# Layer 0's output projection inside its last attention group, added to x by an accumulating DMA

**Profile.** One profiled execution on the slowest core, in us unless ns is written; L12 is line 12 of the kernel. 1 busy time (PEld: TensorE's weight loads), 2 busy tenths in 40 slices (PEclk: granted clock), 3 DMA queues, 4 the chain that ended last, 5 costly groups with the idle time before them and its releaser, 6 DMA issues.

```text
span 3541.4 us, 86936 instructions; the slowest of 8 cores (3515.1 to 3541.4 us)
## 1 busy us (share of the span) xinstructions
PE 2815.4 (79%) x23832; PEld 1560.6 (44%) x23832; DVE 2307.9 (65%) x3911; ACT 2090.0 (59%) x4491; POOL 2128.7 (60%) x2666
## 2 busy tenths in 40 slices
PE   4888888878888888868788888886977777777768
PEld 2555555544333333324455555554533333333323
DVE  5555555535888888875555555553567878778783
ACT  4677776655666666643566666665455656556540
POOL 6555555413888888883555455542167878778870
PEclk9999999998888888859999999998987788768957
DMA  6311221136766676659322222221777778775755
GB/s 156 61 41 38 42 49 40 36 112 150 138 129 133 132 132 132 125 116 268 91 47 47 47 48 46 39 45 20 231 133 117 112 120 142 110 113 102 129 103 193
DMA packets 837806, 359.88 MB, mean 102 GB/s; under 512 B 646928, under 2 KB 811408, under 8 KB 837344
## 3 DMA queue, kind: packets, MB, share of 16 engines
q1 hardware_dynamic: 654432, 228.22, 30.7%
q0 software_dynamic: 103488, 58.72, 13.1%
q10 hardware_dynamic: 79424, 67.39, 6.4%
HBM read 171.25 MB, written 101.06 MB: 77 GB/s over the span
## 4 chain that ended last, share of the span: by engine, by line
PE 40%; issue 15%; DVE 15%; POOL 13%; DMA 8%; ACT 6%; SPq 1%; DVEq 1%; ACTq 1%; POOLq 0%
POOL sb_work L1372 10%; PE ps L489 9%; DVE sb_work L1186 8%; PE ps L628 6%; PE ps L460 6%; DMA sb_work<-sb_work 5%; PE ps L595 4%; PE ps L682 4%; PE ps L541 3%; DVE sb_work L1155 2%; PE ps L706 2%; ACT sb_work L906 2%; PE ps L547 2%; PE ps L718 2%; ACT ps L935 1%
## 5 line engine op out<-in xcount | busy, mean ns | idle before, releaser
L1372 POOL TENSOR_TENSOR sb_work<-sb_work 128x896 bf16<-128x896 f32 (+9 forms) x816 | 1123.4, 1388 | 252.8 <-DVE sb_work L1186 157.5
L1186 DVE TENSOR_TENSOR_SCAN sb_work<-ps,sb_cf 128x640 f32<-128x640 f32 (+8 forms) x528 | 809.2, 1567 | 231.3 <-ACT ps L935 126.0
L935 ACT ACTIVATE ps<-ps 128x896 f32<-128x896 f32 (+9 forms) x816 | 607.5, 758 | 386.0 <-PE ps L682 343.6
L906 ACT ACTIVATE sb_work<-ps,sb_cf 128x512 bf16<-128x512 f32 (+1 forms) x1024 | 661.5, 664 | 225.7 <-PE ps L595 220.7
L489 PE MATMUL ps<-sb_wi,sb_hT 128*128 128x512 bf16 (+1 forms) x2112 | 645.2, 396 | 27.8 <-DVE sb_qk L1076 24.9
L1186 DVE TENSOR_TENSOR_SCAN sb_work<-ps,sb_work,sb_cf 128x640 f32<-128x640 f32 (+5 forms) x288 | 522.3, 1853 | 62.1 <-ACT ps L935 38.6
L682 PE MATMUL ps<-sb_kT,sb_q 64*128 64x512 bf16 (+3 forms) x1392 | 433.5, 404 | 127.2 <-DVE sb_work L1186 116.2
L628 PE MATMUL ps<-sb_Vb,sb_work 128*128 128x129 bf16 x4352 | 467.5, 227 | 81.6 <-ACT sb_work L906 51.8
L628 PEld LDWEIGHTS ps<-sb_Vb,sb_work 128*128 128x128 bf16 x4352 | 326.5, 101 | 396.7 <-issue 254.0
L595 PE MATMUL ps<-sb_q,sb_kT 128*128 128x128 bf16 x4352 | 449.5, 226 | 0.0
L541 PE MATMUL ps<-sb_wi,sb_hT 128*128 128x256 bf16 (+1 forms) x2112 | 299.5, 291 | 46.8 <-ACT sb_kf L866 24.6
(11 more groups left out here) (99 smaller groups left out, 3621.3 us busy)
## 6 DMA issues: line engine op xcount, KB each, us to landing
sb_work<-xp SPq DMA_DIRECT2D x64, 512.0 KB, 6.5
sb_wi<-win POOLq DMA_DIRECT2D x32, 1024.0 KB, 10.6
k0p<-sb_stg SPq DMA_DIRECT2D x128, 128.0 KB, 1.9
v0p<-sb_stg SPq DMA_DIRECT2D x128, 128.0 KB, 2.0
x1p<-sb_work ACTq DMA_DIRECT2D x32, 512.0 KB, 3.9
k1p<-sb_stg ACTq DMA_DIRECT2D x128, 128.0 KB, 2.3
v1p<-sb_stg ACTq DMA_DIRECT2D x128, 128.0 KB, 2.9
sb_work<-x1p SPq DMA_DIRECT2D x32, 512.0 KB, 5.9
```

The source lines that it names most:

```text
L906: ins = act.activation(out=o_, in_=i_, func=AF.Exp, bias=cf[:, F_BT + g * 16 + x["d"]:F_BT + g * 16 + x["d"] + 1])
L935: act.activation(out=z, in_=z, func=AF.Sigmoid, scale=-0.125).then_inc(sem["act_sg"], 1)
L1186: dve.tensor_tensor_scan(out=WW[:nq, h, cc:cc + wd][:, ::-1], data0=z[:, ::-1], data1=m_, initial=1.0 if x["first"] else WW[:nq, h, cc + w ...
L1372: pool.tensor_tensor(out=a16[n % NA][:nq, 0:wd], in0=WW[:nq, h, cc + 1:cc + wd + 1], in1=WW[:nq, h, cc:cc + wd], op=ALU.subtract).then_inc ...
```

**Timings so far.**

- median of 3 runs: 3545.02 us (3537.1 to 3558.65)
- profiled execution: 3543.05 us, span 3541.4 us
- TensorE busy: 2815.4 us (79%)
- VectorE busy: 2307.9 us (65%)
- ScalarE busy: 2090.0 us (59%)
- GpSimd busy: 2128.7 us (60%)
- output product L460, all phases: 1056 matmuls, 255.1 us

**Computes.**

```python
def diff_layer(x, norm_g, w_in, q_norm, k_norm, ..., w_out, layer, past_k=None, past_v=None):
    h = rms_norm(x, norm_g)
    q, k, v, gate = jnp.split(h @ w_in, [D_A, 2 * D_A, 3 * D_A], axis=-1)
    ...
    o = sweep_query_blocks(core, q, k, v)
    o = rms_norm(o, subln_g) * (1.0 - lam_init)
    y = (o.reshape(b, s, D_A).astype(x.dtype) * jax.nn.silu(gate)) @ w_out
    return x + y, k.reshape(b, s, H_A, 2 * DH_A), v
```

**Modification.** In the last group of layer 0, between attention steps, TensorE makes the output product of a tile in two halves of 8 matmuls, two steps apart, as soon as the tile's rows are turned; by the schedule these are tiles 0 to 13. ScalarE copies each half from PSUM into one of two buffers, which lie in the staging buffers of the k and v outputs, and GpSimd issues a DMA that adds the buffer to x1 in DRAM. x was copied there before, DRAM to DRAM, behind group 1's stores. At the boundary only the tiles that are left are made in the old way, and every tile of layer 1's input is loaded from x1. The code has the same weaving for layer 1, with an empty schedule.

```diff
         Vc = sb("Vc", [128, 16, 129], BF16)
-        stg = [sb("stg%d" % i, [128, 2, 256], F32) for i in range(NST)]
+        stage = sb("stage", [128, NST, 2, 256], F32)
+        stg = [stage[:, i] for i in range(NST)]
+        yb = [stage[:, 2 * i:2 * i + 2].rearrange("p a b c -> p (a b c)") for i in range(2)]
...
             return seq
+
+        def woven0(si):
+
+            J, out, last = len(steps0(si)), {}, 0
+            ready = {x: i + 3 for i, kind, g, x in turns0(si) if kind == "o" and g == NG - 1}
+            for t in range(16):
+                at = max(ready[t], last + 2)
+                if at + 2 >= NG * J:
+                    break
+                out[at], out[at + 2] = (t, 0), (t, 1)
+                last = at + 2
+            return out
+
+        def woven1(si):
...
+        def woven(ph):
+            return {} if PHASES[ph][1] else woven0(PHASES[ph][0])
+
+        def rest(ph):
+            done = {t for t, _ in woven(ph).values()}
+            return [t for t in range(tiles(PHASES[ph][0])) if t not in done]
 
...
@@ -426,36 +473,44 @@
 
         def edge(ph):
 
-            out = PHASES[ph - 1] if ph else None
-            norm = PHASES[ph] if ph < 4 else None
-            return out, norm, bool(out and norm and out[0] == norm[0])
+            return rest(ph - 1) if ph else [], PHASES[ph] if ph < 4 else None
+
+        def ring(ph):
+
+            out, norm = edge(ph)
+            order = []
+            for s in range(max(len(out), tiles(norm[0]) if norm else 0)):
+                if s < len(out):
+                    order.append(("o", out[s]))
+                if norm and s < tiles(norm[0]):
+                    order.append(("n", s))
+            return order
 
         def ring_x(ph, which, t):
...
         def tensor_program(pe):
+            def half_product(ph, t, hf, bank):
+                for g in range(NG):
+                    ins = pe.matmul(PS[:, bank, :], oT[:, g, t * 128:(t + 1) * 128], wo[:, g, hf * 512:(hf + 1) * 512], start=g == 0,
+                                    stop=g == 7)
+                ins.then_inc(sem["pe_w"], 1)
+                C.up("pe_w", (ph, t, hf))
+
...
-                out, norm, same = edge(ph)
+                out, norm = edge(ph)
                 for s in range(edge_slots(ph)):
-                    if out and s < tiles(out[0]):
-                        if s == 0:
-                            pe.wait_ge(sem["d_wo"], C("d_wo", ph - 1))
-                        out_product(ph, s)
+                    if s < len(out):
+                        out_product(ph, out[s], out[s - 1] if s else None)
                     if norm and 0 <= s - 2 < tiles(norm[0]):
                         turn_h(ph, s - 2)
                     if norm and norm[1] == 0:
...
@@ -663,6 +717,19 @@
                             fill0(ph, si, g, t, 2 * m, 2 * m + 2)
                     if i < NG * J:
                         values0(ph, si, i, st, J)
+                    if i in outs:
+                        t, hf = outs[i]
+                        r = 2 * t + hf
+                        if r == 0:
+                            pe.wait_ge(sem["d_wo"], C("d_wo", ph))
+                        if r >= 2:
+                            pe.wait_ge(sem["act_w"], C("act_w", (ph, t - 1, hf)))
+                        else:
+                            w2, t2 = ph * NG + NG - 1, tiles(si) - 2 + (r + tiles(si)) % 2
+                            pe.wait_ge(sem["act_v"], C("act_v", (w2, t2)))
+                            pe.wait_ge(sem["dve_qb"], C("dve_qb", (w2, t2)))
+                        pe.wait_ge(sem["dve_t0"], C("dve_t0", (ph, "o", NG - 1, t)))
+                        half_product(ph, t, hf, BK_P0 + r % 2)
 
             def scores1(ph, si, n, us):
                 g, x = n // len(us), us[n % len(us)]
...
         def scalar_program(act):
+            def empty_y(ph, t, hf, bank):
+                act.wait_ge(sem["pe_w"], C("pe_w", (ph, t, hf)))
+                if t == 0 and hf == 0:
+                    uses = sum(1 for w in STG_W.values() if w < (ph + 1) * NG)
+                    for k in range(uses - NST, uses):
+                        act.wait_ge(*stored(k))
+                        act.wait_ge(*k_cast(k))
+                        act.wait_ge(*v_cast(k))
+                if t >= 2 and hf == 0:
+                    act.wait_ge(sem["d_y%d" % (t % 2)], C("d_y%d" % (t % 2), (ph, t - 2)))
+                act.activation(out=yb[t % 2][:, hf * 512:(hf + 1) * 512], in_=PS[:, bank, :], func=AF.Copy).then_inc(sem["act_w"], 1)
+                C.up("act_w", (ph, t, hf))
+
...
@@ -926,6 +1015,9 @@
                         C.up("act_os", (ph, n))
                     for g, t in tile[i]:
                         from_tile0(ph, si, g, t)
+                    if i - 1 in outs:
+                        t, hf = outs[i - 1]
+                        empty_y(ph, t, hf, BK_P0 + hf)
 
             def sigmoid1(ph, n, us):
                 x = us[n % len(us)]
...
+            def add_y(ph, t):
+
+                si, layer = PHASES[ph]
+                if t == 0:
+                    pool.wait_ge(sem["d_xc"], copied(ph))
+                pool.wait_ge(sem["act_w"], C("act_w", (ph, t, 1)))
+                pool.dma_start(out=xout(si, layer, t), in_=yb[t % 2], accum_op=ALU.add).then_inc(sem["d_y%d" % (t % 2)], 16)
+                C.up("d_y%d" % (t % 2), (ph, t), 16)
 
...
@@ -1340,6 +1448,8 @@
                         roots_qk0(ph, si, g, t)
                     for g, p in cast[i]:
                         casts0(ph, si, g, p)
+                    if i - 2 in outs and outs[i - 2][1]:
+                        add_y(ph, outs[i - 2][0])
                     if i in last:
                         g = last[i][0]
                         if g + 1 < NG:
...
@@ -1418,17 +1531,23 @@
 
 
         def sync_program(sp):
-            def load_x(ph, which, t):
-
-                out, norm, same = edge(ph)
-                si, layer = out if which == "o" else norm
-                k, slot = ring_x(ph, which, t)
+            def load_x(ph, k):
+
+                which, t = ring(ph)[k]
+                si, layer = PHASES[ph - 1] if which == "o" else PHASES[ph]
+                slot = k % NX
                 if k >= NX:
-                    was, t2 = ring_was(ph, k - NX)
+                    was, t2 = ring(ph)[k - NX]
                     if was == "o":
                         sp.wait_ge(sem["d_xst%d" % slot], C("d_xst%d" % slot, (ph, k - NX)))
-                    if was == "n" or same:
+                    else:
                         sp.wait_ge(sem["dve_hn"], C("dve_hn", (ph, t2)))
+                if which == "n" and layer:
+                    if t in edge(ph)[0]:
+                        k2, slot2 = ring_x(ph, "o", t)
+                        sp.wait_ge(sem["d_xst%d" % slot2], C("d_xst%d" % slot2, (ph, k2)))
+                    else:
+                        sp.wait_ge(sem["d_y%d" % (t % 2)], C("d_y%d" % (t % 2), (ph - 1, t)))
                 sp.dma_start(out=xt[slot][:span(t), :], in_=xin(si, layer, t)).then_inc(sem["d_x%d" % slot], 16)
                 C.up("d_x%d" % slot, (ph, k), 16)
 
...
                                 turn_k1(ph, si, g, u[1])
 
             def boundary(ph):
-                out, norm, same = edge(ph)
+                out, norm = edge(ph)
                 if norm:
                     sp.dma_start(out=gtile, in_=gtd[norm[1]][:, :]).then_inc(sem["d_g"], 16)
                     C.up("d_g", ph, 16)
-                ahead = NX if same or not (out and norm) else 2
-                for t in range(ahead):
-                    if out:
-                        load_x(ph, "o", t)
-                    if norm and not same:
-                        load_x(ph, "n", t)
+                total, k = len(ring(ph)), 0
                 for s in range(edge_slots(ph)):
-                    if out and s + ahead < tiles(out[0]):
-                        load_x(ph, "o", s + ahead)
-                    if norm and not same and s + ahead < tiles(norm[0]):
-                        load_x(ph, "n", s + ahead)
+                    passed = min(s, len(out)) + (min(s, tiles(norm[0])) if norm else 0)
+                    while k < min(total, passed + NX):
+                        load_x(ph, k)
+                        k += 1
                     if norm is None:
                         continue
...
@@ -1536,11 +1650,15 @@
                     for g in range(1, NG):
                         for p in range(len(pairs_of(si))):
                             pair_out(ph, si, g, p)
+                        if g == 1:
+                            for t in range(len(woven(ph)) // 2):
+                                sp.dma_start(out=xout(si, 0, t), in_=xin(si, 0, t)).then_inc(sem["d_xc"], 16)
                 meet(sp, 2 * ph + 2)
             for i in range(NST):
                 sp.wait_ge(*stored(len(STG) - NST + (i - len(STG)) % NST))
             for i in range(NX):
```

(114 more changed lines are left out.)

2 lines of the change are left out of this document (removed).

**Outcome.** Change in run time: +1.6%.

The changed kernel takes 3645.38 us in the median of all its runs, 3593.43 to 3612.44 us in the undisturbed ones, against 3545.86 us before: a ratio of 1.0162, 95% interval 1.011 to 1.0213, so slower by 1.6%. (The median is that high because two of the runs had one die at a lower granted clock; the ratio leaves those out.) The forecast was 3541 us, 3500 to 3582.

A forecast was written before the change was run, and what follows sets the result against it. It took TensorE to pace the boundary before and ScalarE the changed one, at 66 to 72 us. Last groups and boundaries summed to 2 x (28 - 30) = -4 us, giving 3541 us, range 3500 to 3582.

The forecast's parts named there:

- the two stretches: In each batch half, the last group of layer 0 and the boundary behind it, the places the change touches.
- Three terms of the sum: Last group about +28 us, boundary about 30 us saved, copies of x at no cost; in all 2 x (28 - 30) = -4 us.
- 28 us lost and 30 won: Each batch half: last group grows about 28 us, boundary saves about 30 us.
- 20 of 48 us be hidden: Last group of layer 0: 28 blocks add 48 us of TensorE, of which 20 are taken as hidden.
- this very serialization: Last group: after each block, score and value matmuls and exponential follow one another; ScalarE's copy adds about 0.6 us.
- the 14 DRAM to DRAM copies as costless: Copies of x run where the DMA engines are at 0.18 and should cost nothing.
- not 30: Boundary behind layer 0: falls from some 98 us to 66 to 72 us, about 30 us saved at each of two.
- That ScalarE would set the pace: Changed boundary: ScalarE, needed for 43.39 us in all with waits between operations, paces it at 66 to 72 us.
- a first load alone: Start of the changed boundary: ScalarE's remaining work stands behind a first load, given no size of its own.
- The accumulating DMAs are off the path: Last group and boundary: the adds to DRAM leave the path if each lands within about 8 us.
- The forecast's other side: Blocks hardly hidden, adds hold two buffers: last groups +45 us, boundaries save 25, 3585 us; slower by over 1% had 0.21.

**Why the prediction was wrong.**

The forecast was no change (3541 us); the kernel became 1.6% slower. It had the two stretches right and their directions: work of TensorE leaves a boundary that TensorE paces and goes into a last group that has some room. That the two nearly cancel (28 us lost and 30 won, in each of two halves) was wrong. Three terms of the sum failed, all in the same direction.

**The main cause: the woven product in blocks of eight matmuls takes as much time in the last group as it has.** The product, moved from the boundary into the gaps between attention steps, is 28 blocks of 1.74 us, 48.7 us in each last group. The forecast let 20 of 48 us be hidden there, for +28 us; this is the step that failed. The last groups grew by 43.5 and 50.0 us, so that 5 us were hidden in the first and none in the second. A block stands in TensorE's queue ahead of the next step's scores; the exponential of 0.69 us covers only its beginning, then ScalarE idles until the block ends, and afterwards TensorE idles for the exponential. Two steps took 3.54 us. With the same matmuls in parts of four, one part in each step, two steps took 2.74 us, the last groups 97.9 and 105.6 instead of 116.5 and 129.8 us, and TensorE's wait for exponentials fell from 20.0 to 2.9 us. Putting ScalarE's copy out of PSUM behind the next exponential, with the blocks whole, gave only 6.3 and 3.6 us. The forecast had named this very serialization and still took 20 us off, without a row that gives the 20. The one sign of hiding in the kernel before are its middle groups, which carry the next group's projection: they keep TensorE busy for 71.62 - 49.92 = 21.7 us more than the last group and are only 10 us longer. But they carry it two matmuls at a time, as the forecast itself said; such rows bear on another size of block.

**The copies of x were not free.** The forecast saw the DMA engines at a busy share of 0.18 in the middle groups and took the 14 DRAM to DRAM copies as costless. A mean share says nothing of a burst: issued all at once on the queue of the k and v stores, they made one of those stores land after 41 us instead of 2, ScalarE waited for one of the four staging buffers, and the second groups grew by 10.5 and 4.7 us. Spread three to a group they cost nothing that the groups show (84.1 against 83.1, and 96.7 against 97.3 us). That the copies in one burst cost this is shown; whether by their place in the queue or by filling the DMA engines is open.

**The boundaries gave back 18.2 and 17.0 us, not 30.** That ScalarE would set the pace is borne out in part: with the square of each tile done twice, 1.06 us more of ScalarE for each, the boundaries grew by 10.6 and 10.7 us, of 17 put in. Undersized was the time in which ScalarE stands idle: it was busy for 44.13 of 80 us in the changed boundary, about as before (43.39 of 98). Once the product is gone, a run of four tiles takes some 15 us with ScalarE busy for 11 to 12. And the start takes 18 us with ScalarE busy for 3.93: a load of 6.98 us, then the store of the first left-over tile's sum (5.06 us) and only then the load that needs its ring slot (4.07 us). The forecast counted a first load alone. That this chain costs its full length was read from the chain of waits and not tried by moving the left-over tiles. TensorE's granted clock in the first boundary was lower too, 0.83 to 0.88 on the eight cores against 0.95 to 0.97 before, which the forecast did not count; the cores with a higher clock there were not the faster ones (0.88 and 88.2 us, 0.84 and 87.5 us), and what it costs in all is open.

**What held.** The accumulating DMAs are off the path, as forecast: with plain writes in their place each stretch stayed within 1 us. Layer 1's phases, from their first scores on, changed by -4.2 and +0.6 us. The forecast's other side, last groups longer by 45 us and boundaries shorter by 25, came near for the last groups, and slower by over 1% had a chance of 0.21; it left out the copies, took too much for the boundaries and put part of the loss on the adds, which took none.

The account: last groups +93.5, second groups +15.2, boundaries -35.2, the rest -4.4, in sum +69.1 us in the median core of the profiled executions, of which the timed ratio shows 0.0162 x 3546 = 57 us. With the product in parts of four and the copies spread, the ratio to the kernel before was 1.0013 (0.9982 to 1.0044) and the median core was 9.2 us longer: the last groups still cost 24.9 and 25.8 us and the boundaries give back 17.5 and 17.1, so that the weaving still wins nothing. The remainder, about -8 us in the other stretches, was not followed up. Why the second sequence's last group grew by 6.5 us more than the first's, with the same 28 blocks, was not found; 5.6 us of that went away with the parts of four.

**What to carry to other kernels.**

How much idle time of an engine can be filled in a loop that bounces between two engines depends on the size of the pieces. Here blocks of 1.74 us beside an exponential of 0.69 us hid 5 of 48.7 us and then none, and the same work in pieces of 0.86 us hid 24 and 23. So compare the piece with the other engine's operation before counting any of it as hidden, and take the hiding share only from filler of the same size. Ask of a burst of background transfers who issues a transfer behind it and waits for it, not how busy the DMA engines are on average. When the pacing engine's work is taken out of a stretch, size what remains by the next engine's busy time plus its start-up chain and its waits.

**What was not expected of the hardware.**

The granted clock was 0.96 in the woven last group of the first sequence on every core, with TensorE busy for 90.40 of 116 us on the core shown, against 0.81 to 0.84 before, with 49.92 of 74 us. It fell to 0.54, near the lower of its two levels (1.2 and 2.4 GHz), for the 10 us behind the thin start of the boundary, in which TensorE had been busy for 10.19 of 18 us; the full boundary of before had 0.98 as a whole. An accumulating DMA of 512 KB from SBUF to DRAM landed in 5.3 us, a plain one in 3.0, and the path was the same with either. And one copy of 512 KB from DRAM to DRAM landed in 4.4 us (median of three) when issued apart from the others, but 41.3 us in a burst of 14 (the median of the four that the DMA view lists there), with 128 KB stores issued behind it at around 20 us.
